# A mixture-of-experts stage: pairwise gather, 2048-column splits, and the inner rows turned at the end of their step

### Which function is being tuned?

```python
def moe_ffn(h, w_router, b_router, w1, w3, w2):
    ht = h.reshape(bsz * seq, d)                       # 256 x 1024
    logits = ht @ w_router + b_router                  # 8 experts
    top_val, top_idx = lax.top_k(logits, TOP_K)        # 2 of 8
    top_w = jax.nn.softmax(top_val, axis=-1)
    combine = jnp.sum(jax.nn.one_hot(top_idx, N_EXPERTS) * top_w[..., None], axis=1)
    y = jnp.zeros_like(ht)
    for e in range(N_EXPERTS):                         # w1, w3: 1024 x 2816, w2: 2816 x 1024
        y = y + combine[:, e:e + 1] * swiglu(ht, w1[e], w3[e], w2[e])
    return y

def swiglu(h, w1, w3, w2):
    return (jax.nn.silu(h @ w1) * (h @ w3)) @ w2
```

### What was edited?

The gather fills the rows of two experts at once: `picks` is 256 columns wide, and a second pair of tiles (`pair_hi`, `pair_lo`) alternates with `hT_hi` and `hT_lo`. The fills for the next pair stand in the steps 1 and 2 of both experts of a pair, two of eight blocks each. The weights are split, waited for and released by kind, in one instruction of 2048 columns, no longer in two of 1024. The transposes of a chunk's inner rows move from the middle of the next step to the end of its own, after the down product of the chunk before; ScalarE and VectorE take the turned rows first in a step, then the down weights' split, and the second kind's split comes after the gate. The loop over experts is written out on the three engines. Some tiles moved: silu and gate have a tile of their own (`moe_act`), and two others share space with the mixer's. The core of the diff (ScalarE, then VectorE, then TensorE):

```diff
-            def split_piece(i, g, odd):
-                kind, cols = i // 2, slice(i % 2 * PIECE, (i % 2 + 1) * PIECE)
+            def split_kind(kind, g, odd):
                 act.wait_ge(moe_raw[odd][kind], g * 8 + (16 - 8 * odd))
                 if isinstance(g, int) and g == 0:
                     act.wait_ge(used[kind], MIX_SPLITS)
                 else:
-                    act.wait_ge(moe_used[i], g)
-                act.activation(high[:, kind, cols], (raw, raw_odd)[odd][:, kind, cols], ACT.Copy).then_inc(moe_hi[i], 1)
+                    act.wait_ge(moe_used[kind], g)
+                act.activation(high[:, kind, :], (raw, raw_odd)[odd][:, kind, :], ACT.Copy).then_inc(moe_hi[kind], 1)
...
+            def gather_high(fill, i, at):
+
+                act.wait_ge(gathered, fill + 1)
+                for k in range(2 * i, 2 * i + 2):
+                    ins = act.activation(slots_hi[fill // 4 % 2][:, k, :], bank[at][:, k % 2 * SEQ:(k % 2 + 1) * SEQ],
+                                         ACT.Copy, scale=par(1, "g_ffn", k, k + 1))
+                ins.then_inc(gather_hi, 1)
...
-                    if (at != 0 or carry) and not (isinstance(g, int) and g == 1):
-                        for i in range(UP, PIECES):
-                            split_piece(i, g - 1, 1 - odd)
-                    if at == 1 and carry:
-                        y_high(n - 1)
-                    if not last:
-                        split_piece(0, g + 1, 1 - odd)
                     if at != 0 or carry:
                         hidden_high(g - 1, 1 - odd)
+                        if at == 1 and carry:
+                            y_high(n - 1)
+                        if not (isinstance(g, int) and g == 1):
+                            split_kind(2, g - 1, 1 - odd)
                     if not last:
-                        for i in range(1, UP):
-                            split_piece(i, g + 1, 1 - odd)
-                    act.wait_ge(moe_used[UP - 1], g + 1)
-                    act.activation(silu[:, odd, 0, :], bank[odd][:, 0:CH], ACT.Silu).then_inc(moe_silu, 1)
+                        split_kind(0, g + 1, 1 - odd)
+                    act.wait_ge(moe_used[1], g + 1)
+                    act.activation(moe_act[:, odd, 0, :], bank[odd][:, 0:CH], ACT.Silu).then_inc(moe_silu, 1)
+                    if not last:
+                        split_kind(1, g + 1, 1 - odd)
                     if at == 0 and carry:
                         take_back(n - 1)
                     if at in (1, 2) and more:
-                        gather_high(n + 1, at - 1, 1 - p)
+                        gather_high(2 * n + 3 + at, 2 * p + at - 1, 7)
...
-                for i in range(UP, PIECES):
-                    split_piece(i, g, p)
                 hidden_high(g, p)
+                split_kind(2, g, p)
                 y_high(n)
...
-            def split_piece(i, g, odd):
-                kind, cols = i // 2, slice(i % 2 * PIECE, (i % 2 + 1) * PIECE)
-                dve.wait_ge(moe_hi[i], g + 1)
-                tt(low[:, kind, cols], (raw, raw_odd)[odd][:, kind, cols], high[:, kind, cols].bitcast(F32),
-                   ALU.subtract).then_inc(moe_lo[i], 1)
+            def split_kind(kind, g, odd):
+                dve.wait_ge(moe_hi[kind], g + 1)
+                tt(low[:, kind, :], (raw, raw_odd)[odd][:, kind, :], high[:, kind, :].bitcast(F32),
+                   ALU.subtract).then_inc(moe_lo[kind], 1)
...
+            def one_hot_pair(e):
+
+                for i in range(2):
+                    for b in range(NB):
+                        ins = ts(picks[:, b, i * P:(i + 1) * P], const("iota"), place[:, b, e + i:e + i + 1], None,
+                                 ALU.is_equal)
+                ins.then_inc(picked, 1)
...
-                    if at == 0 and more:
-                        one_hot(picks, n + 1, 7, picked)
+                    if at == 0 and more and p == 0:
+                        one_hot_pair(n + 2)
                     if at == 0 and carry:
                         one_hot(picks_back, n - 1, 7, picked_back)
                     if at != 0 or carry:
-                        for i in range(UP, PIECES):
-                            split_piece(i, g - 1, 1 - odd)
-                    if at == 1 and carry:
-                        y_low(n - 1)
+                        hidden_low(g - 1, 1 - odd)
+                        if at == 1 and carry:
+                            y_low(n - 1)
+                        split_kind(2, g - 1, 1 - odd)
                     if not last:
-                        split_piece(0, g + 1, 1 - odd)
-                    if at != 0 or carry:
-                        hidden_low(g - 1, 1 - odd)
+                        split_kind(0, g + 1, 1 - odd)
+                    dve.wait_ge(moe_used[1], g + 1)
+                    dve.wait_ge(moe_silu, g + 1)
+                    tt(moe_act[:, odd, 1, :], moe_act[:, odd, 0, :], bank[odd][:, CH:2 * CH],
+                       ALU.mult).then_inc(moe_gated, 1)
                     if not last:
-                        for i in range(1, UP):
-                            split_piece(i, g + 1, 1 - odd)
-                    dve.wait_ge(moe_used[UP - 1], g + 1)
-                    dve.wait_ge(moe_silu, g + 1)
-                    tt(gated_h[:, odd, 0, :], silu[:, odd, 0, :], bank[odd][:, CH:2 * CH],
-                       ALU.mult).then_inc(moe_gated, 1)
+                        split_kind(1, g + 1, 1 - odd)
                     if job:
                         job()
                     if at in (1, 2) and more:
-                        gather_low(n + 1, at - 1, 1 - p)
+                        gather_low(2 * n + 3 + at, 2 * p + at - 1, 7)
...
-            def gather(n, i, free, to=7):
-
-
-                pe.wait_ge(picked, n + 1)
+            def gather(fill, i, free, to):
+
+                pe.wait_ge(picked, fill // 4 + 1)
                 if free is not None:
                     pe.wait_ge(side_done, free)
+                for k in range(2 * i, 2 * i + 2):
+                    for b in range(NB):
+                        for part in range(2):
+                            ins = pe.matmul(bank[to][:, k % 2 * SEQ:(k % 2 + 1) * SEQ],
+                                            h_parts[part][:, b, k * P:(k + 1) * P], picks[:, b, :],
+                                            start=(b + part == 0), stop=(b + part == NB), skip_group_check=True)
+                ins.then_inc(gathered, 1)
...
-            def hidden(g, odd, kind, p, rows=None):
-
-
-                if kind and rows:
+            def hidden(g, odd, kind, slots, p, rows=None):
+
+
+                if rows is not None:
                     pe.wait_ge(side_done, rows)
+                pe.wait_ge(moe_lo[kind], g + 1)
                 w = parts(kind, KT // 2)
                 for j in range(KT // 2):
-                    k, i = kind * KT // 2 + j, 2 * kind + j // 2
-                    if j % 2 == 0:
-                        pe.wait_ge(moe_lo[i], g + 1)
-                    ins = product(bank[odd][:, :], cut(hT, everything, k, slice(p * P, (p + 1) * P)),
+                    k = kind * KT // 2 + j
+                    ins = product(bank[odd][:, :], cut(slots, everything, k, slice(p * P, (p + 1) * P)),
                                   cut(w, everything, j, everything), k == 0, k == KT - 1)
-                    if j % 2:
-                        ins.then_inc(moe_used[i], 1)
+                ins.then_inc(moe_used[kind], 1)
 
             def turn_hidden(g, odd):
                 pe.wait_ge(moe_gated, g + 1)
                 for f in range(2):
-                    ins = pe.transpose(bank[6][:, f * P:(f + 1) * P], gated_h[:, odd, 0, f * P:(f + 1) * P], ident)
+                    ins = pe.transpose(bank[6][:, f * P:(f + 1) * P], moe_act[:, odd, 1, f * P:(f + 1) * P], ident)
                 ins.then_inc(moe_turned, 1)
 
             def down(g, odd, first, last):
 
                 pe.wait_ge(moe_g_lo, g + 1)
+                pe.wait_ge(moe_lo[2], g + 1)
                 w = parts(2, 2)
                 h = (ys_hi[:, odd, 0, :], ys_lo[:, odd, 0, :])
                 for f in range(2):
-                    pe.wait_ge(moe_lo[4 + f], g + 1)
                     for half in range(2):
                         ins = product(bank[4 + half][:, :], cut(h, everything, slice(f * P, (f + 1) * P)),
                                       cut(w, everything, f, slice(half * 512, (half + 1) * 512)),
                                       first and f == 0, last and f == 1)
-                    ins.then_inc(moe_used[4 + f], 1)
-
-            def turn_of(n, p, carry, more, free):
+                ins.then_inc(moe_used[2], 1)
+
+            def turn_of(n, p, carry, more, slots, free):
 
                 def step(c, odd, job=None):
                     g = n * NCH + c
                     at = c if isinstance(c, int) else None
                     if at == 0:
-                        pe.wait_ge(side_done, free if carry else free - 1)
```

(121 more changed lines are left out.)

10 lines of the change are left out of this document (2 added, 8 removed).

### What did one profiled run look like?

How to read it: one execution, slowest core, us unless ns; L and a number is a source line. 1 busy time by engine, 2 the same in 40 slices (tenths; PEclk the granted TensorE clock), 3 DMA queues, 4 the chain that set the end, 5 groups by cost and what they waited for, 6 DMA issues and landing times.

```text
span 1560.8 us, 21965 instructions
## 1 busy us (share of the span) xinstructions
PE 1486.8 (95%) x7752; PEld 1247.2 (80%) x7752; DVE 1294.0 (83%) x1826; ACT 976.5 (63%) x1237; POOL 9.0 (1%) x28
## 2 busy tenths in 40 slices
PE   7998989999999998998999999999999999999995
PEld 6886767899998976676888888888888888888884
DVE  6989885777446968966899899999999999999994
ACT  6554424534434745334788778887787887877872
POOL 0000000000000000000000000000000000000000
PEclk9999999999999999998899999999999999999997
DMA  7453344365654434444499898998988989889991
GB/s 260 148 161 108 108 135 152 120 214 189 188 182 142 150 121 135 135 135 189 173 377 362 330 360 336 353 360 336 355 351 342 352 336 362 344 346 358 356 372 54
DMA packets 106304, 385.75 MB, mean 247 GB/s; under 512 B 6272, under 2 KB 48512, under 8 KB 72448
## 3 DMA queue, kind: packets, MB, share of 16 engines
q1 hardware_dynamic: 106240, 384.92, 67.3%
HBM read 383.84 MB, written 1.05 MB: 247 GB/s over the span
## 4 chain that ended last, share of the span: by engine, by line
PE 82%; DVE 11%; ACT 2%; issue 2%; DMA 1%; SPq 0%; POOL 0%; DVEq 0%; ACTq 0%; POOLq 0%
PE bank L1604 25%; PE bank L1606 24%; PE bank L1605 24%; DVE low L1101 2%; PE bank L2062 2%; PE bank L2104 1%; ACT high L514 1%; PE bank L1791 1%; PE bank L2081 1%; DMA raw<-w_in_dram 1%; DVE ca L1176 1%; PE bank L1623 1%; PE bank L1851 1%; DVE bu L1078 1%; DVE H L1236 1%
## 5 line engine op out<-in xcount | busy, mean ns | idle before, releaser
L1604 PE MATMUL bank<-high,hT_hi 128*128 128x512 f32 (+1 forms) x1216 | 470.8, 387 | 17.2 <-DVE G L1236 8.3
L1606 PE MATMUL bank<-low,hT_hi 128*128 128x512 f32 (+1 forms) x1216 | 459.8, 378 | 0.0
L1605 PE MATMUL bank<-high,hT_lo 128*128 128x512 f32 (+1 forms) x1216 | 458.4, 377 | 0.0
L514 ACT ACTIVATE high<-raw 128x2048 fp32r<-128x2048 f32 x99 | 189.6, 1915 | 319.9 <-PE bank L1606 315.1
L1106 DVE TENSOR_TENSOR low<-raw_odd,high 128x1024 fp32r<-128x1024 f32 x264 | 317.2, 1222 | 29.4 <-ACT high L523 21.7
L1106 DVE TENSOR_TENSOR low<-raw,high 128x1024 fp32r<-128x1024 f32 x264 | 316.9, 1223 | 28.6 <-ACT high L523 20.7
L1101 DVE TENSOR_TENSOR low<-raw,high 128x2048 fp32r<-128x2048 f32 x99 | 226.6, 2289 | 118.1 <-ACT high L514 117.7
L523 ACT ACTIVATE high<-raw 128x1024 fp32r<-128x1024 f32 x264 | 279.0, 1060 | 69.5 <-PE bank L1606 47.4
L523 ACT ACTIVATE high<-raw_odd 128x1024 fp32r<-128x1024 f32 x264 | 279.3, 1060 | 67.2 <-PE bank L1606 42.8
L1604 PEld LDWEIGHTS bank<-high,hT_hi 128*128 128x128 f32 x1216 | 232.8, 191 | 63.2 <-issue 24.9
L1606 PEld LDWEIGHTS bank<-low,hT_hi 128*128 128x128 f32 x1216 | 232.0, 191 | 42.3
(11 more groups left out here) (278 smaller groups left out, 1347.6 us busy)
## 6 DMA issues: line engine op xcount, KB each, us to landing
raw<-moe_w_dram SPq DMA_DIRECT2D x132, 1024.0 KB, 6.7
raw_odd<-moe_w_dram SPq DMA_DIRECT2D x132, 1024.0 KB, 6.7
raw<-w_in_dram SPq DMA_DIRECT2D x50, 1024.0 KB, 5.2
raw<-ffn_w_dram SPq DMA_DIRECT2D x33, 1024.0 KB, 5.3
raw<-w_branch_dram SPq DMA_DIRECT2D x8, 1024.0 KB, 5.0
raw<-w_out_dram SPq DMA_DIRECT2D x8, 1024.0 KB, 5.0
X<-x_dram SPq DMA_DIRECT2D x2, 512.0 KB, 4.3
out_dram<-X SPq DMA_DIRECT2D x4, 256.0 KB, 3.2
```

The costliest lines, as they stand in the source:

```text
L514: act.activation(high[:, s, :], raw[:, s, :], ACT.Copy).then_inc(hi_ready[s], 1)
L1604: pe.matmul(dst, w[0], m[0], start=start, stop=False, skip_group_check=True)
L1605: pe.matmul(dst, w[1], m[0], start=False, stop=False, skip_group_check=True)
L1606: return pe.matmul(dst, w[0], m[1], start=False, stop=stop, skip_group_check=True)
```

### How long did it take before?

| | before |
|---|---|
| median time of 3 runs | 1559.33 us (1559.12 to 1560.92) |
| the profiled execution | 1562.6 us, its span 1560.8 us |
| TensorE busy over the span | 95% |
| VectorE, ScalarE busy over the span | 83%, 63% |
| expert stage | from about 740 us to the end |
| 1100 to 1200 us: TensorE, VectorE, ScalarE busy | 100.00, 94.04, 80.11 us |
| 1100 to 1200 us: granted TensorE clock, share of the DMA engines, GB/s | 1.00, 0.90, 350 |
| chain that ended last, by engine | PE 82%, DVE 11%, ACT 2%, issue 2%, DMA 1% |

### Faster or slower?

About level: a run takes 0.43% more time than it did.

| | median us | ratio to before | 95% interval |
|---|---|---|---|
| before | 1560.68 (6 runs) | | |
| after | 1567.66 (6 runs) | 1.0043 | 1.0029 to 1.0058 |

The change makes the kernel slower, by 7.0 us. The span of the profiled run is 1568.1 us (1560.8 before).

A forecast was written before the change was run, and what follows sets the result against it. The prediction took TensorE to set the time in the expert stage, with VectorE off the path. From 1559.3 us, less 13.2 for the gather, plus 4 for stalls and 2.2 for the tail, came 1552.3 us; range 1545 to 1560.

The forecast's parts named there:

- in plain steps nothing stalls: Expert stage, chunk steps without an earlier output to split or six one-hots before that: TensorE was expected not to stall.
- 0.4 us of slack: In one step, gate and down weights were each expected ready about 0.4 us before the transposes and down matmuls want them.
- The rival that was named: Without the 0.4 us of slack, transposes wait 0.3 us for the gate in 88 steps: 26 us, 1579 us; slower got 0.09.
- The gather, 13.2 us to be saved: On TensorE, after the first gather, seven fills (24.4 us) become three of 256-column matmuls (11.2 us), saving 13.2 us.
- The first fill: The first gather on TensorE runs at half pace, 0.22 us a matmul, and was expected to stay so.
- The splits, 0.15 us of VectorE each: On VectorE one instruction per kind saves 0.15 us, about 5 us an expert, off the path, so it buys only slack.
- Stalls of 4 us: Steps with the earlier expert's output to split, or six one-hots before that, stall about 0.9 us each, 4 us in all.
- The tail, 2.2 us: Last chunk's down weights are split whole and after the inner rows, so TensorE waits about 2.2 us more.

### Why was the prediction wrong?

The forecast was 1552 us and 0.85 for faster; the kernel took 1567.66 and got slower. The main cause: with splits of 2048 columns, taken later in the step, the weights for the next chunk come too late. Where ScalarE had waited 35.6 us for them in the expert stage, it now waits 109.3, and the delay runs through VectorE and the gate to TensorE, the engine that sets the time. With only the order of the loads altered, so that the next chunk's first two weight blocks are asked for ahead of the down weights, these waits were gone and the kernel took 1555.53 us, 12.1 less. With splits of 1024 columns put back and the rest as changed it took 1551.54.

**The step that failed: in plain steps nothing stalls.** The prediction walked through one step on ScalarE, VectorE and TensorE and found 0.4 us of slack at the gate and at the down weights. For data that are there this holds: with the loads in time, whole splits in the new order ran at 8.49 us a plain step in the experts with the first pair of tiles, with ScalarE never waiting for a transfer, and a split could begin 0.4 us after its usual 3.1 before its step grew longer. What the walk left out is the fourth party, the loads, and that 0.4 us is less than they scatter by. A buffer is loaded again when VectorE has finished it, and the issuing engine does its waits in program order: the down weights' block first, then the next chunk's two. The timelines show, all from a step's start (the middle column is the changed kernel with splits of 1024 columns, halves for short):

| | before | halves, new order | after |
|---|---|---|---|
| the down weights' load is issued | 2.9 us | 4.2 | 5.0 |
| the next chunk's first load is issued | 3.6 | 4.9 | 5.7 |
| its split starts if the data are there | 1.6 | 2.6 | 3.2 |
| so time to land, in a step of 8.5 (before) or 8.6 us | 6.5 | 6.3 | 6.1 |
| ScalarE's waits for transfers, 760 to 1530 us | 35.6 | 41.0 | 109.3 |

For the next chunk's first load, issue to landing has a median of 6.7 us and went up to 8.1 in the trace after. So the data are a little late in all three. The difference is what lateness does. With halves, a split that began 1.4 us late left the step at the 8.99 us that it takes anyway: VectorE works on the first half while ScalarE does the second, and the gate came 3.37 us after the late start. With whole splits it comes 4.16 us after it. There a split 0.5 us late cost its step 0.3 us (8.81 against 8.49 from hidden product to hidden product), and one 2.1 us late cost 1.15 (10.14 against 8.99). Over all plain steps the cost begins with a split that starts 3.5 us into its step with whole splits, and only after 4.3 us with halves (at 4.28 us a step lost nothing with halves, 0.8 us with whole splits). Step by step against the kernel with the reordered loads, the losses add up to 11.7 us, nearly all of it in 21 steps. With the down weights' split put first again, their load is issued at 4.5, ScalarE's waits fell to 56.0 us and the time to 1557.89 us; with splits of 1024 columns alone put back it was 1551.54 us. In the kernel with the reordered loads the same block is asked for one step earlier, 7.6 us into it, and has over 12 us until its split.

The Trainium skill, DMA: Bandwidth & Descriptors, section Queues, rings and completion order, says that each DMA engine takes a queue's descriptors in ring order. The trace after agrees: the down weights' block took 4.9 us from issue to landing, the next chunk's first, issued 0.7 us behind it, 6.7, and its second 8.6 (medians), while with the reordered loads, issued apart, each took 4.9. The part that the change moved lies ahead of that queue, in the issuing engine's wait for the down weights' buffer.

**Waits are not losses.** 73.7 us more of ScalarE's waiting became about 12 us of time: up to 0.7 us of each wait is time in which the split could not have started anyway, and the slack takes more of it. What is left reaches TensorE through the gate, since the transposes that need it now stand at the end of the same step, where they had been 2.8 us into the next one. The kernels with halves and with reordered loads have the transposes in the same place and lose next to nothing by it in the steps.

**The rival that was named**, the kernel at 1579 us, had the direction and the waiting instruction right, transposes behind a late gate, with 26 us for it. Its reason was that the 0.4 us of slack would not be there, in all 88 steps. The slack was there; late data used it up, in some steps.

**The gather, 13.2 us to be saved.** The count of matmuls was right: steps with a gather show 25.1 us for it before and 11.3 after, 13.8 less. But with the gather alone the kernel took 1551.9 us, 8.9 less than before. A cost that was in no term is as large as this gap of 4.9 us: with the second pair of slot tiles TensorE needs 0.233 us from matmul to matmul instead of 0.228, 0.12 us in each of 44 steps, 5.3 us. With the two pairs of tiles exchanged, the slow steps moved to the other experts. The first fill, expected to keep its pace of 0.22 us a matmul, took 6.37 us for its 32 matmuls where it had taken 7.06.

**The splits, 0.15 us of VectorE each.** Right: 2 x 1.223 - 2.289 = 0.157 us. The Trainium skill, VectorE: DVE Perf Modes, section The TRN2 errata, gives (N + 151) / 0.96 ns for a float32 tensor_tensor add, from which an estimate for one instruction less is 0.157 us; the subtractions of this trace agree. It was right too that this would buy no time by itself: with the instructions back and halves again the kernel was 16.1 us faster.

**Stalls of 4 us.** The forecast had them where the earlier expert's output is split and where six one-hots stand ahead. With the loads in time, those steps show nearly nothing (8.7 to 8.85 and 9.42 to 9.57 us, as with halves); only the two that have an earlier output to split and no gather take 8.93 us against 8.61. The term of 4 us measured about 0.6.

**The tail, 2.2 us.** From the end of the down product before to the last one TensorE waits 3.2 us before (1534.82 to 1538.01) and 5.3 after (1539.43 to 1544.74), 2.1 more. That is the forecast.

Sum by what was measured: the gather -8.9, the transposes and the order with it about 0 (1551.54 against 1551.9), whole splits +16.1, of which about 12 are late loads. For the other 4 the traces with reordered loads and with halves show 1.9 us more waiting ahead of the last down product, 1.4 us more for that product itself at a lower granted clock, and 1.2 us in the first two steps; no run isolated them.

### What carries over to other kernels?

Count the loads as an engine of its own in a walk through a step: when does the buffer come free, behind which other waits does its load stand, and how long is it then until its data are due; compare that with the time from issue to landing and its scatter, and hold the slack of the step against it. A coarser instruction or a split moved back in the order releases a buffer later and lengthens the way from late data to their user, even when the engine itself has less to do; and where several loads share one issuing order, the one released last decides for all behind it. When a loss of this kind shows up, reordering the loads is a cheap repair to try.

### What did the runs show of the hardware that was not expected?

- Half a microsecond in a buffer's release decided about 10 us of the kernel's time: with the down weights' load issued 5.0 us into the step instead of 4.5, all else but the order of two pieces of work equal, ScalarE waited 109.3 us instead of 56.0 and the kernel took 9.8 us more.
- The time from issue to landing of the same load, the second of three of 1024 KB that go out within 1.3 us, ran from 6.2 to 8.1 us in the trace after, with a median of 6.7. The one ahead of it took 4.9, the one behind it 8.6.
- A matmul's pace depended on the tile that its stationary operand lay in: 0.228 us with hT_hi and hT_lo, 0.233 with pair_hi and pair_lo, all else equal, at a granted clock of 1.00. The down product, with ys_hi and ys_lo, takes 0.233 as well. Why is open; the tiles' place in memory differs, and other places were not tried.
- After a short idle time at the end, TensorE ran its last down product at the lower of the two clock levels in some traces and not in others. After: 4.5 us idle, granted clock 0.50, 0.43 us from matmul to matmul against 0.23 ahead of it, 4.8 us for the twelve. Before: 2.4 us idle, 0.43 us apart for most of them, 4.2 us in all. With the pairwise gather alone it was idle for 2.4 us as well and stayed at 0.23 us apart, 2.7 us in all, and so with halves (2.6 us idle, granted clock 1.00). The three traces with over 4 us of idle time all fell; at 2.4 us it went both ways, so the length of the idle time alone does not decide it. Why is open.
